# The sink of the softmax as a third matmul into the bank of the sums

## The edit

The sink is no longer added by VectorE. A small bf16 operand `sinkT` is built once: row 0 holds the exponentials of the sinks rounded to bf16, row 1 what the rounding left, the other rows are zero. After the two matmuls with ones that sum the probabilities of a key head, a third with the same ones reads `sinkT` with a stride of zero over the 128 queries and adds to the same bank. ScalarE waits for the bank itself and takes the logarithm straight from PSUM. On VectorE the multiply by the inverse now stands in front of the pooling's last part, where it stood behind it. The parameters' tile grows from 227 to 237 columns: all 16 sinks on every partition, and two columns that pick row 0 and row 1.

```diff
@@ weighted (TensorE)
                 for kb in range(2):
-                    o = e.matmul(banks[bd][p * 64:(p + 1) * 64, :], ones[:, 0:64], pt[p][kb],
-                                 start=kb == 0, stop=kb == 1, tile_position=(0, p * 64))
+                    e.matmul(banks[bd][p * 64:(p + 1) * 64, :], ones[:, 0:64], pt[p][kb],
+                             start=kb == 0, stop=False, tile_position=(0, p * 64))
+                o = e.matmul(banks[bd][p * 64:(p + 1) * 64, :].rearrange("p (c q) -> p c q", c=4), ones[:, 0:64],
+                             sinkT[:, 8 * p + 4 * v:8 * p + 4 * v + 4].unsqueeze(2).to_broadcast([128, 4, 128]),
+                             start=False, stop=True, tile_position=(0, p * 64))
             o.then_inc(*up("ov", (v, n)))
@@ ahead of the steps (TensorE)
+        e.wait_ge(*at("sinkT", 0))
@@ inverse (ScalarE)
-            e.wait_ge(*at("den", (v, n)))
-            e.activation(out=den_t, in_=den_t, func=AF.Ln).then_inc(*up("lden", (v, n)))
+            e.wait_ge(*at("ov", (v, n)))
+            if (v, n) > (0, 0):
+                e.wait_ge(*at("attn", (v, n - 1) if n else (0, 7)))
+            e.activation(out=den_t, in_=banks[K.held.get(("dd", v, n), 0)], func=AF.Ln).then_inc(*up("lden", (v, n)))
+            K.empties(("dd", v, n), "lden", (v, n))
@@ ahead of the norm of q and k (VectorE)
+        e.wait_ge(*at("es", 0))
+        e.tensor_copy(out=sinkhi, in_=esink).then_inc(*up("sk", 0))
+        e.wait_ge(*at("sk", 0))
+        e.tensor_tensor(out=sinklo, in0=esink, in1=sinkhi, op=ALU.subtract).then_inc(*up("sk", 1))
+        e.wait_ge(*at("sk", 1))
+        e.tensor_scalar(out=sinklo, in0=sinklo, scalar1=par[:, 236:237], scalar2=None, op0=ALU.mult).then_inc(*up("sk", 2))
+        e.wait_ge(*at("sk", 2))
+        e.scalar_tensor_tensor(out=sinkT, in0=sinkhi, scalar=par[:, 235:236], in1=sinklo, op0=ALU.mult,
+                               op1=ALU.add).then_inc(*up("sinkT", 0))
@@ normalize (VectorE)
-            bo, bd = K.held.get(("o", v, n), 0), K.held.get(("dd", v, n), 0)
-            e.wait_ge(*at("ov", (v, n)))
-            if (v, n) == (0, 0):
-                e.wait_ge(*at("es", 0))
-            else:
-                e.wait_ge(*at("attn", (v, n - 1) if n else (0, 7)))
-            e.tensor_tensor(out=den_t.rearrange("p (c q) -> p c q", c=4), in0=banks[bd].rearrange("p (c q) -> p c q", c=4),
-                            in1=esink[:, 4 * v:4 * v + 4].unsqueeze(2).to_broadcast([128, 4, 128]),
-                            op=ALU.add).then_inc(*up("den", (v, n)))
-            K.empties(("dd", v, n), "den", (v, n))
-            yield
+            bo = K.held.get(("o", v, n), 0)
             e.wait_ge(*at("rec", (v, n)))
             e.tensor_tensor(out=qa[:, 4 * v:4 * v + 4, n * 128:n * 128 + 128], in0=banks[bo].rearrange("p (c q) -> p c q", c=4),
                             in1=den_t.rearrange("p (c q) -> p c q", c=4), op=ALU.mult).then_inc(*up("attn", (v, n)))
             K.empties(("o", v, n), "attn", (v, n))
-            yield
@@ the steps (VectorE)
             if i % 2 == 0:
                 pooling = pool(i // 2)
-            norm = normalize((i - 1) // 8, (i - 1) % 8) if i else iter((0, 0))
             next(pooling)
-            next(norm)
+            if i:
+                normalize((i - 1) // 8, (i - 1) % 8)
             if i % 2 == 1:
                 next(pooling)
-            next(norm)
-        for part in normalize(1, 7):
-            pass
+        normalize(1, 7)
```

More of the change, by code:

```diff
@@ L135, in build_program @@
     xT_d = din("xT", (D, TT))
-    par_d = din("par", (128, 227))
+    par_d = din("par", (128, 237))
     cpar_d = din("cpar", (128, 65))
@@ L164, in build_program @@
     ring = [sb(f"ring{i}", (128, SLOT), BF16) for i in range(NBASE)]
-    par = sb("par_s", (128, 227), F32)
+    par = sb("par_s", (128, 237), F32)
     cpar = sb("cpar_s", (128, 65), F32)
@@ L177, in build_program @@
     accb = sb("accb", (128, D), BF16, place_a)
-    esink = sb("esink", (128, 8), F32)
+    esink = sb("esink", (128, 16), F32)
+    sinkhi = sb("sinkhi", (128, 16), BF16)
+    sinklo = sb("sinklo", (128, 16), F32)
+    sinkT = sb("sinkT", (128, 16), BF16)
     place_b = place[0]
@@ L216, in build_program @@
     g_v = [par[:, 160 + 16 * i:176 + 16 * i] for i in range(3)]
-    pscale, gq, gk, sinks = par[:, 208:216], par[:, 216:217], par[:, 217:218], par[:, 219:227]
+    pscale, gq, gk, sinks = par[:, 208:216], par[:, 216:217], par[:, 217:218], par[:, 219:235]
     valid = cpar[:, 0:1]
@@ L1221, in build_program @@
              "bz", "const", "gs", "mod_", "mod", "gate02", "gate1", "sq_d", "rs", "nt_d", "h_d", "act", "xd", "qrec", "lden", "qn",
-             "pt_d", "den", "rec", "attn", "pl", "pooled", "gm", "merged", "acc", "prod",
+             "pt_d", "den", "rec", "attn", "pl", "pooled", "gm", "merged", "sk", "sinkT", "acc", "prod",
              "sq_p", "nt_p", "xp", "pt_p", "ldp", "ldt0", "ldt1", "st", "modp", "ldx0", "ldx1", "ldx2", "ldx3"] + [f"slot{i}" for i in range(NSLOT)]
@@ L1259, in _host_layout @@
     xTfull = np.ascontiguousarray(x.T)
-    par = np.zeros((128, 227), np.float32)
+    par = np.zeros((128, 237), np.float32)
     par[:, 0:16] = f(inputs["c"])[0].reshape(16, 128).T
@@ L1268, in _host_layout @@
     sinks = f(inputs["sinks"])[0]
-    for p in range(2):
-        par[p * 64:(p + 1) * 64, 219:227] = sinks[8 * p:8 * p + 8]
+    par[:, 219:235] = sinks
+    par[0, 235] = 1.0
+    par[1, 236] = 1.0
     rb = f(inputs["rel_bias"])
```

## What the kernel has to compute

```python
sink = jnp.broadcast_to(sinks.astype(jnp.float32).reshape(1, 1, N_KV_HEADS, GQA_GROUP, 1, 1),
                        logits.shape[:-1] + (1,))
p = jax.nn.softmax(jnp.concatenate([logits, sink], axis=-1), axis=-1)[..., :-1]
out = jnp.einsum('bnkgqj,bnjkd->bnqkgd', p.astype(v.dtype), vband)
```

## Baseline

| what | value |
|---|---|
| time, median of 3 | 2856.49 us (lowest 2854.27) |
| the profiled execution's own time | 2854.01 us |
| its span, slowest core | 2852.5 us |
| TensorE busy | 2657.6 us, 93% of the span |
| VectorE busy | 1401.1 us, 49% |
| ScalarE busy | 624.7 us, 22% |
| GpSimd busy | 808.1 us, 28% |
| 1275 to 1450 us: TensorE / VectorE / ScalarE / GpSimd busy | 125.06 / 95.90 / 80.86 / 79.72 us |
| granted TensorE clock there | 0.85 (0.98 over the span) |
| addition of the sink (L997), 16 times | 684 ns each |
| logarithm and exponential (L776, L778), 16 times each | 631 ns each |
| multiply by the inverse (L1003), 16 times | 692 ns each |
| sums of probabilities (L529), 64 matmuls | 426 ns each, overlapping |

### Profiler output for the unedited kernel

One profiled execution on the slowest core, in us unless ns is written; L12 is line 12 of the kernel. 1 busy time (PEld: TensorE's weight loads), 2 busy tenths in 40 slices (PEclk: granted clock), 3 DMA queues, 4 the chain that ended last, 5 costly groups with the idle time before them and its releaser, 6 DMA issues.

```text
span 2852.5 us, 42764 instructions; the slowest of 8 cores (2846.0 to 2852.5 us)
## 1 busy us (share of the span) xinstructions
PE 2657.6 (93%) x14435; PEld 1350.6 (47%) x14435; DVE 1401.1 (49%) x2299; ACT 624.7 (22%) x812; POOL 808.1 (28%) x649
## 2 busy tenths in 40 slices
PE   0489999999999999997699999989999999999999
PEld 0256666666666665453233333434444444444444
DVE  0221666666666665625624455252255555555554
ACT  1343333333333311655410000143000000000000
POOL 1157667666666730005510000000000000000000
PEclk9889999999999999999899999999999999999999
DMA  9998778787888863242234343436444444454442
GB/s 213 181 148 145 132 130 140 130 138 133 134 137 137 134 103 60 38 95 32 38 52 78 64 81 60 82 60 103 71 78 66 82 75 78 70 89 74 68 81 119
DMA packets 76529, 280.27 MB, mean 98 GB/s; under 512 B 8608, under 2 KB 9248, under 8 KB 76064
## 3 DMA queue, kind: packets, MB, share of 16 engines
q0 software_dynamic: 71136, 257.46, 54.2%
q1 hardware_dynamic: 5184, 20.07, 2.0%
HBM read 526.53 MB, written 8.39 MB: 188 GB/s over the span
## 4 chain that ended last, share of the span: by engine, by line
PE 90%; DVE 3%; issue 2%; ACT 2%; DMA 2%; another core or an unknown queue 1%; SPq 0%; POOL 0%; DVEq 0%; ACTq 0%; POOLq 0%
PE ps L397 45%; PE ps L373 27%; PE ps L592 8%; PE ps L596 4%; PE ps L466 4%; DMA xT_s<-xT 1%; PE ps L348 1%; ACT hT L678 0%; PE ps L361 0%; DVE sumA L1022 0%; DVE tmpA L892 0%; PE ps L335 0%; ACT hT L664 0%; ACT hT L658 0%
## 5 line engine op out<-in xcount | busy, mean ns | idle before, releaser
L397 PE MATMUL ps<-hT,ring 128*128 128x384 bf16 (+1 forms) x6944 | 1312.1, 348 | 9.8 <-ACT hT L678 9.8
L914 DVE SCALAR_TENSOR_TENSOR xT_s<-ps,der,xT_s 128x384 f32<-128x384 f32 (+1 forms) x1712 | 1031.0, 671 | 82.5 <-PE ps L373 81.6
L397 PEld LDWEIGHTS ps<-hT,ring 128*128 128x128 bf16 x6944 | 679.8, 98 | 611.4 <-issue 15.7
L373 PE MATMUL ps<-act,ring 128*128 128x384 bf16 (+2 forms) x3520 | 681.7, 347 | 0.0
L935 DVE TENSOR_TENSOR act<-sg,ps 128x384 bf16<-128x384 f32 (+1 forms) x220 | 133.6, 608 | 837.2 <-PE ps L397 792.7
L1137 POOL TENSOR_TENSOR acc<-prod,acc 128x2048 f32<-128x2048 f32 x98 | 443.5, 4526 | 154.0 <-ACT prod L707 153.5
L373 PEld LDWEIGHTS ps<-act,ring 128*128 128x128 bf16 x3520 | 339.6, 98 | 308.9 <-issue 0.2
L719 ACT ACTIVATE sg<-ps 128x384 f32<-128x384 f32 (+1 forms) x220 | 116.9, 533 | 1412.4 <-PE ps L397 1412.0
L1127 POOL DMA_DIRECT2D ring<-w_f_gu x176 | 94.7, 538 | 518.5 <-PE ps L397 359.4
L592 PE MATMUL ps<-hT,ring 128*128 128x512 bf16 x1024 | 233.1, 381 | 3.3 <-ACT mixedT L798 3.0
L707 ACT ACTIVATE prod<-ring,scf 128x2048 f32<-128x2048 bf16 x105 | 209.7, 1997 | 44.1 <-POOL acc L1137 43.9
(11 more groups left out here) (104 smaller groups left out, 953.3 us busy)
## 6 DMA issues: line engine op xcount, KB each, us to landing
ring<-w_f_gu POOLq DMA_DIRECT2D x176, 512.0 KB, 7.4
ring<-w_ada POOLq DMA_DIRECT2D x144, 512.0 KB, 10.1
ring<-w_f_down POOLq DMA_DIRECT2D x88, 512.0 KB, 6.6
xT_s<-xT SPq DMA_DIRECT2D x16, 576.0 KB, 41.5
ring<-w_ga POOLq DMA_DIRECT2D x16, 512.0 KB, 5.2
ring<-w_up POOLq DMA_DIRECT2D x16, 512.0 KB, 6.7
ring<-w_gb POOLq DMA_DIRECT2D x16, 512.0 KB, 5.1
ring<-w_o POOLq DMA_DIRECT2D x16, 512.0 KB, 6.7
```

The source lines that it names most:

```text
L373: o = e.matmul(banks[b][:, 0:n], t[:, m * 128:(m + 1) * 128], src, start=i == 0, stop=i == len(parts) - 1)
L397: o = e.matmul(banks[b][:, 0:n], tiles[part, j][:, kc, :], hT[:, kc, b0:b1], start=kc == 0, stop=kc == 15)
L914: e.scalar_tensor_tensor(out=xT[:, m, b0:b1], in0=banks[b][:, 0:b1 - b0], scalar=gate_v[gate][:, m:m + 1], in1=xT[:, m, b0:b1], op0=ALU.mu ...
```

## Timing with the edit

The edit saved 0.52% of the run time.

The changed kernel takes 2841.08 us in the median of 5 runs (lowest 2837.49); the kernel before took 2854.27 to 2856.49 us when nothing disturbed it. The ratio is 0.9948, 95% interval 0.9936 to 0.996: 14.8 us less, 11.4 to 18.3.

The account below looks back on a forecast made before the run. TensorE's waits for VectorE's multiply, 41.2 us, were taken to set the pace. 7 x 2.2 + 7 x 0.9 = 22 us gained, less 4 us for matmuls, gives 18 us less: 2838 us, range 2825 to 2850.

Parts of the forecast that it names:

- the order on VectorE: In the steps where VectorE was free: multiply no longer behind the pooling's last part, counted within about 0.9 us less.
- The main mechanism: In the attention steps: ScalarE takes the logarithm while VectorE still sums, so the multiply and bank come sooner, 22 us gained.
- Who bounds the stage: In the sixteen attention steps: TensorE stands 41.2 us, in 14 waits, for VectorE's multiply, which returns the bank.
- The two ways from sums to multiply: Two kinds of attention step: 2.2 us less where VectorE is inside pooling sums, 0.9 us where free; seven waits each.
- The clock: Around the attention stage: the granted clock, 0.85 on average, may add a little to the gain; no size given.
- The third matmul: In each attention step: two added matmuls, overlapping as a pair, cost about 0.25 us, 4 us in all.
- The way to the other side: Attention steps: third matmul doesn't overlap or reads its zero-stride operand slowly, some 14 us, other waits grow; ends at 2865 us.

## Afterwards

### Why the prediction came near the time and had the order on VectorE wrong

The prediction was 2838 us, 18 us less, range 2825 to 2850; measured were 2841.08 us, 14.8 us less by the ratio of 0.9948. The main mechanism held. The step that failed is the order on VectorE, which was counted as gain and cost 12.9 us. That the sum came out near the truth all the same is luck: a gain that it left out offset half of that loss.

**The main cause.** The time fell because the sink's addition left VectorE, so that ScalarE takes the logarithm when TensorE has finished the sums and not when VectorE comes to them. With this alone (the changed kernel with the order on VectorE as it was) the attention stage, first score matmul to first gate matmul, took 127.5 us where the kernel before took 152.1, means of the eight cores: 24.6 us less, and the kernel took 2830.39 us. The change also moved the multiply by the inverse ahead of the pooling's last part, and that gave 12.9 us back: 140.4 us. The difference is the measured 11.7 us of the stage.

**Who bounds the stage: right.** The prediction said that TensorE stands for the multiply, because a bank comes back only with it. It stood 41.2 us for it before and 10.7 us after (18.6 with the order as it was).

**The two ways from sums to multiply: right in size.** Forecast were 2.2 us less in the steps where VectorE is inside the pooling sums, and 0.9 us less in the others. The trace shows 7.96 to 5.68 us and 3.12 to 2.26 us, 2.3 and 0.9 us less. But the order has no part in the 0.9 us: with the multiply behind the last part it was 2.26 us too.

**The order: wrong, and the step that failed.** The prediction counted it as part of the gain that "the multiply no longer stands behind the pooling's last part". It follows one buffer and doesn't ask what VectorE does next. In the changed kernel VectorE idled up to 10 us ahead of the multiply, then did the last part, and the next product of probabilities waited behind it; ScalarE stood 20.4 us for that product, where the kernel before had 7.8 and the changed kernel with the order as it was 9.7. Set beside that last kernel, on the slowest core of each, the new order did bring the bank back sooner: TensorE waited 10.7 us for the multiply and not 18.6. But its other waits were 19.9 us and not 4.0, and it was busy 106.9 us and not 102.9 with the same matmuls. The same move made alone in the kernel before lengthened the stage by 6.4 us, to 158.5 us (2859.98 us). That it cost twice as much with the addition gone fits VectorE's idle time ahead of the multiply, 49.6 us in the stage against 24.7 there, but no run tries that by itself.

**VectorE's load: left out of the sum.** The prediction priced the addition only where it stood in the way. But with the order as it was VectorE is busy for 97 of 129 us, and its load sets a part of the pace. Sixteen additions of the sink's kind and length (686 ns, 11 us in all) put back with nobody waiting for them lengthened the stage from 127.5 to 133.6 us. So of the 24.6 us, 6.1 are VectorE's freed time. The other 18.5 are what is left, the earlier logarithm with the third matmul already paid; they aren't VectorE's load, for with those additions it was busy longer than in the kernel before, 104.5 us against 95.2. The forecast of 18 us, which holds the same terms, comes near these 18.5; the stage's 11.7 us are 18.5 + 6.1 - 12.9.

**The clock.** The granted clock of the stage rose from 0.84 to 0.89 as TensorE's waits shrank (0.92 with the order as it was), and its 384-column matmuls went from 380 to 369 ns in the mean (357). The prediction said that this may add a little. For the 225 such matmuls that is about 2.5 us, an estimate from these means; it is a part of the terms above and not one of its own.

**The third matmul: right in the sum, wrong in how.** Forecast were 0.25 us a step for two matmuls that overlap as a pair, 4 us in all. The step got 0.45 us longer, for the pairs fell out of step: the second key head's stream now runs one matmul behind the first's. Without the third matmul (and so without the sink) the stage was 4.5 us shorter, so of 16 x 0.45 = 7.2 us some 2.7 were hidden behind waits. With the same ten matmuls issued by turns of the key heads they paired again, 1.20 us instead of 1.44, and the stage was 3.6 us shorter.

**The way to the other side: didn't happen.** It held that the zero-stride operand is read slowly, at 14 us, and the other waits grow. A sink matmul takes 379 ns in the median, as those with ones beside it. The other waits did grow, by 14 us for all that isn't the multiply (5.7 to 19.9), but that is the order's doing: with the order as it was they were 4.0 us.

Not settled: each stage was read from one execution of each kernel, on eight cores that differ by 1 to 5 us. The clock's part was not tried by itself. No run has the logarithm taken early and the addition still in its old place, so the 18.5 us are a remainder. The order as it was and the matmuls by turns together weren't run.

### What to carry to other kernels

When a link leaves a chain of engines, look again at what each in-order engine has queued behind the link: an order that fitted the old chain or seems to free a buffer sooner can put slack work ahead of urgent work. Filler work belongs where the engine would otherwise idle, that is ahead of a wait that ends late; behind it, it cost 12.9 us of this stage. A sign is an engine that idles ahead of a wait and is itself waited for right after. And where small matmuls run in pairs on two halves of the array, try issuing them by turns: here an added one broke the pairs, and turns brought them back, for 3.6 us of the stage.

### What the runs showed of the hardware

Matmuls for the two halves of the array's columns ran ahead of their order in the program. In the kernel before, a step's program is two value matmuls and two matmuls of sums for the first key head, then the same for the second; the records show, in all sixteen steps, all four value matmuls first, then all four sums, in pairs 0.01 to 0.05 us apart, one pair in about 0.22 us. With five matmuls per head the second head's began only one slot after the first's. The Trainium skill, "TensorE: Matmul & The Clock Gate", Part 3, says that small matmuls with different tile positions can run concurrently in the same array, and with this the trace agrees. The same part says that matmuls start and end strictly in program order; here the recorded starts disagree (the ends are modelled by the profile and can't tell): in one step of the changed kernel a value matmul of the second head started at 1293.79 us, before either sink matmul (1294.19 and 1294.43 us), though the first head's sink matmul stands ahead of it in the program.

Additions of 128 x 512 on VectorE took 676 to 700 ns where one operand lay in PSUM, beside GpSimd's products or not, and 684 to 1777 ns where both lay in SBUF. Of these every one above 701 ns began while GpSimd was inside a product. The Trainium skill, "SBUF — State Buffer", section "Who interferes with whom", says that a VectorE instruction with two SBUF inputs contends with a GpSimd instruction that reads SBUF, and one with at most one, outside the two-port modes, doesn't. The runs agree. So an addition put in as a stand-in has to have its operands where the real one has them: sixteen with both in SBUF lengthened the stage by 12.2 us, sixteen with one in PSUM by 6.1 us, in the same place of the same kernel.
